# Dealing the state products of a linear-attention scan out among its narrow score products

## The chip, the cores and the metric

One core of a Trainium2 chip runs one program. The time is the device time of one execution in microseconds (us); the median of three executions of the kernel before is 1815.48 us (1814.99 to 1817.98). A separate, profiled execution gives the trace that every row below comes from.

The engines are named as in the profile: PE is TensorE's matmul, PEld its weight load, DVE is VectorE, ACT is ScalarE, POOL is GpSimd, SP is SyncE (it issues most transfers). An entry that ends in "q" (DVEq) is the sequencer of that engine.

## What is computed

The program is one inference step of a two-layer decoder: a gated linear attention layer, then a sparse attention layer, each with a feed-forward block. Only the scan of the first layer matters here. For each of its four heads (key width 128, value width 256, 512 prompt tokens) the reference runs over chunks of tokens:

```python
def step(S, xs):
    qc, kc, vc, gc = xs
    b = jnp.cumsum(gc, axis=2)
    o_inter = jnp.einsum('bhck,bhkv->bhcv', qc * jnp.exp(b), S)
    ...
    a = jnp.einsum('bhik,bhjk,bhijk->bhij', qc, kc, decay)
    o = o_inter + jnp.einsum('bhij,bhjv->bhiv', a, vc)
    S_new = jnp.exp(b_last[:, :, 0, :, None]) * S + jnp.einsum('bhck,bhcv->bhkv', kc * jnp.exp(b_last - b), vc)
    return S_new, o
```

The scores `a` need a decay between every pair of tokens; the state update is one product of decayed keys with values for each chunk.

## The kernel before

The kernel uses chunks of 128 tokens, so a head has four (`TT` = 4). A chunk's scores are built in eight column strips of 16 queries (`NSUB` = 8, `SUB` = 16), because the decays of a strip are taken from a middle token of it. Strip s multiplies a 128 x 16(s+1) block of decayed keys with 16 columns of decayed queries: 32 narrow products in a head, which the trace records as 64, since an f32 product is done in two. The four products of the state update of a head are 128x128 by 128x256 (recorded as eight).

All engines walk one hand-written list, and each does its own part of every word in it:

```python
GLA_STEPS = [... ("kt0 at0 vb0 da2 u0 xp2 kt1 at1 vb1 db2 st0 "
                  "o0 vb2 u1 xq2 dq2 sq0 om0 nr0 vb3 da3 xp3 st1 "
                  "o1 kt2 at2 db3 vb4 u2 xq3 sq1 om1 vb5 nr1 kt3 at3 dq3 vb6 st2 "
                  "hr0 o2 sq2 vb7 u3 om2 nr2 dd0 dt0 dm0 st3 o3 sq3 om3 nr3").split()]
```

The words that matter, with the lines that appear in the rows (the number is the head, or for `vb` the decode sequence):

- `kt`: PE transposes the four chunks of decayed keys (L2725); ACT copies them out (L1257), which signals `kt_ready`. The state update needs that copy as its weights.
- `at`: PE clears the bank with a product of zeros (L2731) and does the 64 narrow records (L2738). DVE then masks the scores (L1917).
- `u`: PE waits for `kt_ready` and for a free slot 0 and does the four state products (L2747). DVE folds them into the running state (L1929, L1931).
- `vb`: PE first does the small products of the decode sequence before (L2714), then spreads one decode sequence's value row over the partitions (L2770); ACT has scaled the decode state (L1311); DVE adds the two (L1971) and frees the slot.
- `da`: DVE computes exponents for a later head (L1888, L1891, L1897, ten instructions). `xp`: ACT takes their exponentials (L1183 to L1185). `db`: DVE and POOL multiply them with queries and keys (L1904, L1905, and L934 on POOL).
- `o`: PE computes the head's output (L2758, L2761), ACT copies it (L1267). `sq`, `om`, `nr`: ACT squares it (L1286), PE takes the mean square (L2791), ACT, DVE and POOL normalise (L1301, L1796, L1981).

Four PSUM slots are handed out in the order of the list: `at` uses slot 3, `u` slot 0, `o` slot 1; `kt`, `vb` and `om` take turns on slot 2, so each of these starts only when the reader of the previous one has freed it. The waits that matter are therefore: PE's `kt1` behind DVE's `vb0`; PE's `kt2` behind DVE's `vb3`; PE's `om1` behind DVE's `vb4`. On ACT the copy `kt1` stands behind `xp2`, and that behind DVE's `da2`; the copy `kt2` stands behind `xp3` and the copy of `o1`, and these behind DVE's `da3`.

After the last head PE does twenty products of zeros and then the output projection of the layer; everything after that follows from when this begins.

Of the kernel before, what the change touches and what calls it, by code (L numbers as in the profile page):

```python
# [32 lines left out]
TT = NP // 128  # L33
# [3 lines left out]
GH, DK, DV = 4, 128, 256  # L37
# [65 lines left out]
def trunk(nc, ins, outs):  # L103
    ctx = ExitStack()
    with ctx:
# [34 lines left out]
        identb = carve("identb", 64).bitcast(BF16)  # L140
        zerosb = carve("zerosb", 256).bitcast(BF16)
# [42 lines left out]
        gv = carve("gv", 5 * D).rearrange("p (t n) -> p t n", n=D)  # L184
# [42 lines left out]
        kdt2 = cols("hT", 2 * D, 2 * NP).rearrange("p (s c k) -> p s c k", s=2, c=TT)  # L227
# [235 lines left out]
        kt_ready = sem("kt_ready")  # L463
# [223 lines left out]
        def claim(eng, name, i=None, n=0):  # L687

            s, k = where(name, i, n)
            if not isinstance(k, int) or k > 0:  # L690
                eng.wait_ge(free[s], k)
            return slot[s], full[s]
# [1921 lines left out]
        def _(pe):  # L2614
            mm = nc.tensor.matmul
# [18 lines left out]
            for c in range(DC):  # L2634
                if c % (DC // 2) == 0:
                    pe.wait_ge(x_in[c // (DC // 2)], 16)
                ps, fu = claim(pe, ("xt", c))
# [22 lines left out]
            ps, fu = claim(pe, "grank")  # L2660
# [24 lines left out]
            for h in range(GH):  # L2685
                ps, fu = claim(pe, ("gate", h))
# [3 lines left out]
            for n in range(20):  # L2690
# [4 lines left out]
                ps, fu = claim(pe, ("gv", n))  # L2695
                for k in range(DC):
                    high, rest = gw_high2[:, q % 2, k, :], gw_rest2[:, q // 2, k, 256 * (q % 2):256 * (q % 2) + 256]
                    for hp, w in ((0, high), (0, rest), (1, high)):
                        last = mm(ps[0:rows, 0, 0:256], gh_part[hp][:, k, 128 * t:128 * t + rows], w,  # L2699
                                  start=k == 0 and w is high and hp == 0, stop=k == DC - 1 and hp == 1)  # L2700
# [18 lines left out]
            for what, h in GLA_STEPS:  # L2719
                if what == "kt":  # L2720

                    pe.wait_ge(gdec_ready, h + 1)
                    ps, fu = claim(pe, ("kt", h))
                    for c in range(TT):
                        last = nc.tensor.transpose(ps[:, 0, 128 * c:128 * c + 128], kd2[:, h % 2, 128 * c:128 * c + 128], ident)  # L2725
                    last.then_inc(fu, 1)
                elif what == "at":

                    pe.wait_ge(kp_ready, h + 1)
                    ps, fu = claim(pe, ("at", h))  # L2730
                    mm(ps[:, 0, :], identb, zerosb, start=True, stop=False, skip_group_check=True)  # L2731
                    if h == 0:
                        mm(ps[:, 1, :], identb, zerosb, start=True, stop=False, skip_group_check=True)
                    for c in range(TT):
                        for s in range(NSUB):
                            w = SUB * (s + 1)
                            i0 = 128 * c + SUB * s
                            last = mm(ps[0:w, 0, i0:i0 + SUB], kp2[:, h % 2, KOFF[s] + w * c:KOFF[s] + w * c + w],  # L2738
                                      qp2[:, h % 2, i0:i0 + SUB], start=False, stop=c == TT - 1 and s == NSUB - 1,
                                      skip_group_check=True)  # L2740
                    last.then_inc(fu, 1)
                elif what == "u":

                    pe.wait_ge(kt_ready, h + 1)
                    ps, fu = claim(pe, ("u", h))
                    for c in range(TT):
                        last = mm(ps[:, c // 2, 256 * (c % 2):256 * (c % 2) + 256], kdt2[:, h % 2, c, :],  # L2747
                                  gv[:, c, DV * h:DV * h + DV], start=True, stop=True)
                    last.then_inc(fu, 1)
                elif what == "o":  # L2750
                    pe.wait_ge(at_ready, h + 1)
                    pe.wait_ge(st_ready, h + 1)
                    pe.wait_ge(qe_ready, h + 1)
                    ps, fu = claim(pe, ("o", h))
                    for v in range(2):
                        for c in range(TT):
                            o = ps[:, v, 128 * c:128 * c + 128]
                            last = mm(o, gv[:, c, DV * h + 128 * v:DV * h + 128 * v + 128], at2[:, h % 2, c, :],  # L2758
                                      start=True, stop=c == 0)
                            if c:  # L2760
                                last = mm(o, sT[:, h % 2, c - 1, 128 * v:128 * v + 128],  # L2761
                                          qe2[:, h % 2, 128 * c:128 * c + 128], start=False, stop=True)
                    last.then_inc(fu, 1)
                elif what == "vb":

                    if h:
                        decode_out(h - 1)
                    ps, fu = claim(pe, ("vb", h))
                    for a in range(2):
                        last = mm(ps[:, a, :], sel_part[:, h, :], gvd_part[0:40, 512 * a:512 * a + 512], start=True, stop=True)  # L2770
                    last.then_inc(fu, 1)
                elif what == "dd":
                    decode_out(NS - 1)
                elif what == "dt":
                    ps, fu = claim(pe, ("dt", 0))
                    pe.wait_ge(ogd_ready, 1)
                    for v in range(2):
                        last = nc.tensor.transpose(ps[:, 0, 128 * v:128 * v + 128], od_rows[:, 128 * v:128 * v + 128], ident)
                    last.then_inc(fu, 1)
                elif what == "dm":  # L2780
                    pe.wait_ge(osq_ready, GH)
                    ps, fu = claim(pe, ("dm", 0))
                    for v in range(2):
                        last = mm(ps[:, 0, 0:GH * NS], C("mean_v"), osq_d[:, GH * NS * v:GH * NS * v + GH * NS],
                                  start=v == 0, stop=v == 1)
                    last.then_inc(fu, 1)
                elif what == "om":
                    pe.wait_ge(osq_ready, h + 1 + (h == GH - 1))
                    ps, fu = claim(pe, ("om", h))
                    for v in range(2):  # L2790
                        last = mm(ps[:, 0, :], C("mean_v"), osq[:, v, :], start=v == 0, stop=v == 1)  # L2791
                    last.then_inc(fu, 1)
            for n in range(DC):
# [11 lines left out]
                ps, fu = claim(pe, ("gout", n))  # L2805
# [123 lines left out]
            for what, n in steps():  # L2929
                kind, j = chunks[n]  # L2930
                if what == "z":
                    pe.wait_ge(pw_rest_ready, n + 1)
                    ps, fu = claim(pe, ("z", n))
# [4 lines left out]
                elif what == "nm":  # L2938
                    pe.wait_ge(z_ready, n + 1)
                    ps, fu = claim(pe, ("nm", n))  # L2940
                    dense(ps, lambda k: C("mean_h"), lambda k: sq4[:, n % 4, :], 1).then_inc(fu, 1)
                elif what == "sw":
                    pe.wait_ge(normed, turned[n] + 1)
                    ps, fu = claim(pe, ("sw", n))
                    dense(ps, lambda k: C("swap"), lambda k: z4[:, n % 4, :], 1).then_inc(fu, 1)
                elif what == "gt":
                    pe.wait_ge(pw_rest_ready, len(chunks) + 1)
                    ps, fu = claim(pe, ("gt", 0))
                    split_products(ps, [w[:, :, 0:48] for w in pw_part[0]], u_part).then_inc(fu, 1)
                elif what == "gates":  # L2950
                    pe.wait_ge(z_ready, len(chunks) + 1)
                    ps, fu = claim(pe, ("gates", 0))
                    for t in range(5):
                        rows = 128 if t < TT else NS
                        last = nc.tensor.transpose(ps[0:rows, 0, 48 * t:48 * t + 48], z4[0:48, 0, 128 * t:128 * t + rows],
                                                   ident[0:48, 0:48])
                    last.then_inc(fu, 1)
                else:
# [4 lines left out]
                    ps, fu = claim(pe, ("tok", n))  # L2963
# [394 lines left out]
```

## Time and profile before

| | |
|---|---|
| median of three executions | 1815.48 us (1814.99 to 1817.98) |
| the profiled execution, its own time | 1819.45 us |
| its span in the profile | 1817.5 us |
| instructions | 33516 |
| busy PE, PEld, DVE, ACT, POOL | 93%, 86%, 62%, 45%, 24% |
| the scan's part of the span | about 196 to 297 us |

The span is the time from the first to the last instruction of the profiled execution. The chain of waits follows the work that ended last backwards; a piece of another engine in it means that PE stood still for that engine. The granted clock is the share of TensorE's full 2.4 GHz that the chip allowed; it has two levels in this trace, 1.00 and 0.50 (1.2 GHz), and an average between them where a stretch holds both.

### The profile page before, as it was taken

What the parts mean: (1) busy time and instruction counts of PE and PEld (TensorE: products, weight loads), DVE (VectorE), ACT (ScalarE), POOL (GpSimd) and SP (SyncE); (2) the same over time, 40 slices, a digit from 0 to 9 for tenths busy, and PEclk for the clock granted to TensorE, in tenths of its full rate; (3) what the DMA queues carried; (4) which work ended last, traced back from release to release, by engine and by line L of the source; (5) the groups of instructions that cost most, each with busy time, mean ns of one, the idle gap of its engine ahead of it and who ended that gap; (6) DMA issues with size and microseconds to landing.
All of it is one profiled execution on the core that took longest, in us unless ns stands there. A gap on an engine that the chain in (4) does not pass through costs nothing.

```text
span 1817.5 us, 33516 instructions
## 1 busy us (share of the span) xinstructions
PE 1693.0 (93%) x13615; PEld 1561.8 (86%) x13615; DVE 1125.9 (62%) x1718; ACT 826.0 (45%) x1371; POOL 442.7 (24%) x376
## 2 busy tenths in 40 slices
PE   7999988999999998999789898898988999999997
PEld 6989866999999997999788797676764999999997
DVE  6071366776767675476776764787723686757673
ACT  4253254452635352333455544676753352626261
POOL 4345225100000003445222221587922200000000
PEclk9999779999999999999999899799998999999999
DMA  4212122312313232331321210001285132222221
GB/s 178 93 48 93 50 99 96 140 53 88 140 47 138 75 114 97 112 122 47 117 105 47 93 59 1 1 2 48 78 340 233 51 123 106 94 93 92 92 92 47
DMA packets 26149, 170.15 MB, mean 94 GB/s; under 512 B 2154, under 2 KB 13978, under 8 KB 16234
## 3 DMA queue, kind: packets, MB, share of 16 engines
q1 hardware_dynamic: 23434, 133.31, 19.6%
q0 software_dynamic: 2592, 35.13, 5.2%
q8 instruction: 86, 1.41, 0.3%
q14 instruction: 37, 0.30, 0.1%
HBM read 156.26 MB, written 12.17 MB: 93 GB/s over the span
## 4 chain that ended last, share of the span: by engine, by line
PE 74%; DVE 12%; ACT 8%; issue 3%; POOL 1%; DMA 0%; ACTq 0%; DVEq 0%; SPq 0%; PEldq 0%
PE slot L2890 19%; PE slot L2655 16%; PE slot L2819 14%; PE slot L3007 3%; PE slot L2842 3%; PE slot L2738 2%; PE slot L2624 2%; ACT phase L1695 2%; PE slot L3015 2%; PE slot L2985 1%; PE slot L3145 1%; POOL phase L1070 1%; DVE xt_rest L2384 1%; PE slot L2699 1%; PE slot L3205 1%
## 5 line engine op out<-in xcount | busy, mean ns | idle before, releaser
L2819 PE MATMUL slot<-h_high,w_high 128*128 128x260 f32 x784 | 222.0, 283 | 1.7 <-DVE normed_x L2190 1.7
L2819 PE MATMUL slot<-h_high,w_rest 128*128 128x260 f32 x784 | 221.6, 283 | 0.0
L2819 PE MATMUL slot<-h_rest,w_high 128*128 128x260 f32 x784 | 221.3, 282 | 0.0
L2890 PE MATMUL slot<-u_high,w_high 128*128 128x260 f32 x1024 | 206.7, 283 | 0.0
L2890 PE MATMUL slot<-u_rest,w_high 128*128 128x260 f32 x1024 | 205.7, 282 | 0.0
L2890 PE MATMUL slot<-u_high,w_rest 128*128 128x260 f32 x1024 | 205.4, 282 | 0.0
L2890 PEld LDWEIGHTS slot<-u_high,w_rest 128*128 128x128 f32 x1024 | 157.9, 188 | 0.0
L2890 PEld LDWEIGHTS slot<-u_high,w_high 128*128 128x128 f32 x1024 | 157.4, 188 | 0.5
L2890 PEld LDWEIGHTS slot<-u_rest,w_high 128*128 128x128 f32 x1024 | 157.6, 188 | 0.0
L1070 POOL TENSOR_SCALAR phase<-phase 128x128 f32<-128x128 f32 (+3 forms) x128 | 140.8, 1116 | 47.5 <-DVE phase L1805 47.1
L1012 POOL TENSOR_TENSOR pw_rest<-weights,pw_high 128x1024 fp32r<-128x1024 f32 x18 | 43.4, 2410 | 442.7 <-ACT pw_high L1332 426.3
L2819 PEld LDWEIGHTS slot<-h_high,w_high 128*128 128x128 f32 x784 | 147.8, 189 | 3.2 <-DVE normed_x L2190 2.3
L2819 PEld LDWEIGHTS slot<-h_high,w_rest 128*128 128x128 f32 x784 | 147.5, 188 | 0.0
L2819 PEld LDWEIGHTS slot<-h_rest,w_high 128*128 128x128 f32 x784 | 147.5, 188 | 0.0
L1386 ACT ACTIVATE w_high<-weights 128x1024 fp32r<-128x1024 f32 x64 | 67.8, 1059 | 106.0 <-PE slot L2890 90.6
L2248 DVE TENSOR_TENSOR normed_x<-slot,base 128x520 f32<-128x520 f32 x64 | 44.7, 699 | 109.6 <-PE slot L2890 109.3
L3007 PE MATMUL slot<-xt_high,w_high 128*128 128x256 f32 x256 | 78.2, 305 | 12.4 <-DVE xt_rest L2384 9.9
L2112 DVE TENSOR_TENSOR w_rest<-weights,w_high 128x1024 fp32r<-128x1024 f32 x64 | 78.2, 1222 | 12.0 <-ACT w_high L1386 8.9
L2384 DVE TENSOR_TENSOR xt_rest<-phase,xt_high 128x768 fp32r<-128x768 f32 (+1 forms) x80 | 66.9, 837 | 16.7 <-ACT xt_high L1616 16.5
L1601 ACT ACTIVATE phase<-slot 128x256 f32<-128x256 f32 (+1 forms) x80 | 28.9, 362 | 104.7 <-PE slot L2985 77.3
L1695 ACT ACTIVATE phase<-slot,phase 128x128 f32<-128x128 f32 (+3 forms) x128 | 66.4, 524 | 19.4 <-ACT phase L1709 9.8
L3007 PE MATMUL slot<-xt_rest,w_high 128*128 128x256 f32 x256 | 72.4, 283 | 0.0
(455 smaller groups left out, 4614.7 us busy)
## 6 DMA issues: line engine op xcount, KB each, us to landing
weights<-in_wt SPq DMA_DIRECT2D x47, 2048.0 KB, 8.0
weights<-in_state SPq DMA_DIRECT2D x2, 2048.0 KB, 8.4
out<-weights SPq DMA_DIRECT2D x2, 2048.0 KB, 8.4
weights<-in_w SPq DMA_DIRECT2D x2, 2048.0 KB, 8.7
out<-phase SPq DMA_DIRECT2D x6, 512.0 KB
x_rows<-residual SPq DMA_DIRECT2D x1, 2080.0 KB, 6.7
residual<-x_rows SPq DMA_DIRECT2D x1, 2080.0 KB, 10.6
phase<-in_x_prompt SPq DMA_DIRECT2D x2, 1024.0 KB, 7.0
```

The source lines that it names most:

```text
L1012: nc.gpsimd.tensor_tensor(rest[:, :, :], ring[:, t % 2, :, 128 * (n % 4):128 * (n % 4) + 128], high[:, :, :].bitcast(F32), ALU.subtract).t ...
L1070: last = nc.gpsimd.tensor_scalar(rows, rows, small[:, 8 * (n % 4) + 6 + a:8 * (n % 4) + 7 + a], None, ALU.mult)
L1386: nc.scalar.activation(homes[DOWN_HOME[n % 4]][0][:, :, :], ring[:, s, :, 128 * (n % 4):128 * (n % 4) + 128], ACT.Copy).then_inc(w_high_re ...
L1695: ins_ = nc.scalar.activation(pst[:, n % PST, a, 0:w], scores[:, a, :], ACT.Exp, scale=HD ** -0.5, bias=small[:, 8 * (n % 4) + a:8 * (n % ...
L2112: nc.vector.tensor_tensor(rest[:, :, :], ring[:, s, :, 128 * (n % 4):128 * (n % 4) + 128], high[:, :, :].bitcast(F32), ALU.subtract).then_ ...
L2248: nc.vector.tensor_tensor(halves(gx), tok(ps), halves(rstd_sq), ALU.mult).then_inc(scale_ready, 1)
L2384: nc.vector.tensor_tensor(xt_rest[i % 3][:, 0:w], xt_raw[sp % 2][:, 0:w], xt_high[i % 3][:, 0:w].bitcast(F32), ALU.subtract).then_inc(xt_d ...
L2655: last = mm(ps[0:w.shape[2], a, 0:HT], w[:, k, :], m[:, k, HT * a:HT * a + HT], start=n == 0 and w is high and m is x_high, stop=n == DC - ...
L2819: last = mm(bank, weights[w][:, KH * half + k, :], h_part[m][:, of_h, k, :], start=start and k == 0 and w == 0 and m == 0, stop=k == KH - ...
L2842: last = mm(ps[:, a, 0:HT], w[:, c, :], m[a], start=c == 0 and w is high and m is x_high, stop=c == DC - 1 and w is rest)
L2890: last = mm(ps[:, a, 0:HT], w[:, k, :], m[:, k, HT * a:HT * a + HT], start=k == 0 and w is high and m is x_high, stop=k == DC - 1 and w is ...
L3007: last = mm(psh[:, c, 256 * half:256 * half + 256], w1_part[wp][:, 8 * half + sp, 128 * c:128 * c + 128], xt_part[xp][b][:, 256 + 256 * ha ...
```

## The change

The four state products of a head leave their place in the list (PE no longer does anything at the word `u`; DVE still does its part there) and go into the head's `at`: the first chunk's scores, then the two waits (`kt_ready`, slot 0), then each later chunk's scores followed by the state product of the chunk before, then the last state product. In every chunk, behind the fourth strip, one product of zeros of 128x128 by 128x512 in bf16 is added into the score bank; it changes no value.

```diff
                     mm(ps[:, 0, :], identb, zerosb, start=True, stop=False, skip_group_check=True)
                     if h == 0:
                         mm(ps[:, 1, :], identb, zerosb, start=True, stop=False, skip_group_check=True)
+                    def update(c):
+
+                        return mm(ps_u[:, c // 2, 256 * (c % 2):256 * (c % 2) + 256], kdt2[:, h % 2, c, :],
+                                  gv[:, c, DV * h:DV * h + DV], start=True, stop=True)
+
                     for c in range(TT):
                         for s in range(NSUB):
                             w = SUB * (s + 1)
...
                             last = mm(ps[0:w, 0, i0:i0 + SUB], kp2[:, h % 2, KOFF[s] + w * c:KOFF[s] + w * c + w],
                                       qp2[:, h % 2, i0:i0 + SUB], start=False, stop=c == TT - 1 and s == NSUB - 1,
                                       skip_group_check=True)
+                            if s == 3:
+                                mm(ps[:, 0, :], identb, zerosb, start=False, stop=False, skip_group_check=True)
+                        if c == 0:
+                            pe.wait_ge(kt_ready, h + 1)
+                            ps_u, full_u = claim(pe, ("u", h))
+                        else:
+                            update(c - 1)
                     last.then_inc(fu, 1)
-                elif what == "u":
-
-                    pe.wait_ge(kt_ready, h + 1)
-                    ps, fu = claim(pe, ("u", h))
-                    for c in range(TT):
-                        last = mm(ps[:, c // 2, 256 * (c % 2):256 * (c % 2) + 256], kdt2[:, h % 2, c, :],
-                                  gv[:, c, DV * h:DV * h + DV], start=True, stop=True)
-                    last.then_inc(fu, 1)
+                    update(TT - 1).then_inc(full_u, 1)
```

The list of words, the slots and the programs of DVE, ACT, POOL and SP are the same.

## Rows read from the trace of the kernel before

**Rows 1.** The page: busy PE, and its granted clock in 40 slices of the span.

```profile
PE 1693.0 (93%) x13615; PEld 1561.8 (86%) x13615; DVE 1125.9 (62%) x1718; ACT 826.0 (45%) x1371; POOL 442.7 (24%) x376
...
PEclk9999779999999999999999899799998999999999
```

**Rows 2.** The chain of waits, heads 0 and 1: start us, us, what.

```profile
197.64 8.07 PE slot L2738 x64
205.70 1.15 PE slot L2770 x2
206.85 3.71 PE slot L2747 x8
210.56 0.85 PE slot L2725 x4
211.42 0.43 PE slot L2731
211.84 6.64 PE slot L2738 x64
```

**Rows 3.** The timeline of PE: start us, us; in brackets the idle time before and what ended it.

```profile
227.84 1.99 PE L2747 MATMUL slot<-phase,normed_x 128*128 128x256 f32 x8
231.20 1.98 PE L2791 MATMUL slot<-phase,base 128*128 128x512 f32 x4 [1.37 <-ACT phase L1286]
...
283.65 1.96 PE L2791 MATMUL slot<-phase,base 128*128 128x512 f32 x4 [1.47 <-DVEq L1974]
```

**Rows 4.** Stretches: us, PE, PEld, DVE, ACT, POOL busy, granted clock, DMA share, GB/s.

```profile
199.10:205.70 6.60, 6.60 (x49) 6.28 (x45) 0.00 (x0) 1.91 (x3) 0.00 (x0) 0.50 0.48 153
212.80:216.10 3.30, 3.30 (x40) 3.13 (x39) 1.99 (x5) 3.05 (x3) 0.00 (x0) 1.00 0.03 5
238.10:240.50 2.40, 0.00 (x0) 0.01 (x1) 2.22 (x5) 0.00 (x0) 0.00 (x0) 0.90 0.00 0
242.10:251.00 8.90, 8.90 (x64) 8.46 (x62) 2.68 (x7) 5.89 (x9) 2.93 (x6) 0.50 0.63 208
253.70:257.10 3.40, 3.40 (x9) 2.25 (x8) 3.15 (x6) 2.23 (x4) 0.89 (x1) 0.50 0.89 357
```

**Rows 5.** The timeline of DVE: vb0 and da2, then db3.

```profile
206.89 1.66 DVE L1971 SCALAR_TENSOR_TENSOR weights<-slot,phase,weights 128x256 f32<-128x256 f32 x4 [0.46 <-PE slot L2770]
208.77 0.69 DVE L1888 TENSOR_TENSOR phase<-phase 128x512 f32<-128x512 f32 x1 [0.22 <-DVE weights L1971]
...
209.98 3.03 DVE L1897 TENSOR_TENSOR phase<-phase 128x64 f32<-128x64 f32 x8
...
252.03 1.43 DVE L1904 TENSOR_TENSOR phase<-phase 128x512 f32<-128x512 f32 x1 [0.21 <-DVE normed_x L1917]
253.38 1.75 DVE L1905 TENSOR_TENSOR phase<-phase 128x512 f32<-128x512 f32 x1
```

**Rows 6.** The timeline of ACT: start of xp2, then the copies kt1, kt2, kt3.

```profile
213.05 0.63 ACT L1183 ACTIVATE phase<-phase 128x512 f32<-128x512 f32 x1 [12.02 <-DVE phase L1897]
...
216.12 0.58 ACT L1257 ACTIVATE normed_x<-slot 128x512 f32<-128x512 f32 x1
...
249.06 0.60 ACT L1257 ACTIVATE normed_x<-slot 128x512 f32<-128x512 f32 x1 [0.18 <-ACT phase L1267]
...
263.08 0.60 ACT L1257 ACTIVATE normed_x<-slot 128x512 f32<-128x512 f32 x1 [3.40 <-PE slot L2725]
```

**Rows 7.** The chain of waits, heads 2 and 3.

```profile
240.53 1.09 PE slot L2725 x4
...
242.04 9.04 PE slot L2738 x64
...
256.92 2.06 PE slot L2791 x4
...
262.42 0.63 PE slot L2725 x4
...
263.26 8.62 PE slot L2738 x64
```

## The prediction

> **What bounds the kernel now.** I read the page first: PE is busy 93% of the span, so time is PE's, and its granted clock is low in one place early on, the two slices that hold the scan [rows 1]. Then I read the scan in three views. The chain of waits shows that nearly all of it is PE's own work, the narrow scores above all: 8.07 us in head 0, 6.64 in head 1 [rows 2], 9.04 and 8.62 in heads 2 and 3 [rows 7]. The stretches show why these differ: with the clock at 1.00 they go at 40 records in 3.30 us, at 0.50 at 49 in 6.60 [rows 4]. The timelines of DVE and ACT show something the chain does not: when the copied keys, without which no state product can start, are really there [rows 5, 6]. On that the forecast rests.
>
> **What is removed.** The state products of heads 0 and 2 are on the chain, 3.71 us in head 0 [rows 2], at half clock. Those of heads 1 and 3 are not: head 1's take 1.99 us [rows 3], and behind them PE still stands idle 1.37 us for ACT before the mean square; behind head 3's it stands idle 1.47 us for DVE [rows 3]. Taking these two away saves nothing, and putting them among the scores, which are on the chain, costs their full time.
>
> **Prices.** At half clock: a chunk's sixteen score records 9.04 x 16/64 = 2.26 us [rows 7], a product of zeros 0.43 (the one that clears the bank), four state products 3.71 [rows 2]. At full clock: 16 x 3.30/40 = 1.32 [rows 4], zeros 0.22 (half of 0.43, estimated), state products 1.99 [rows 3]. No row shows narrow and wide products in turn; the separate prices, simply added, are the upper end, the full-clock prices the lower.
>
> **The new wait.** After its first chunk PE now waits for ACT's copy of the keys and for slot 0, with the rest of the scores, the decode products, vb and, in head 1, the output product queued behind it; DVE waits for the scores and for vb, ACT for the output. Slot 0 is free in time. The copy is not, in two heads:
> - Head 1: ACT's copy runs at 216.12 to 216.70 though PE had turned the keys by 211.4, because it stands behind xp2, which began at 213.05 when DVE's da2 ended [rows 2, 6]. And da2 began at 208.77, directly behind DVE's vb0, which ended at 208.55 [rows 5]. So the copy is ready 8.15 us after vb0 ends; PE's turning of the keys, which also waits for vb0's slot, can begin about 0.2 after it ends. From there to the copy is 7.95 us. Before, the scores covered this; now only their first chunk does.
> - Head 2: kt2 begins at 240.53 and its copy ends at 249.06 + 0.60 = 249.66, which is 9.13 us [rows 6, 7]. The scores used to run right through it, to 251.08.
> - Heads 0 and 3: no wait. In head 3 ACT copies at 263.08, while PE is still at the first chunk [rows 6, 7].
>
> **Which clock.** The scores of heads 0, 2 and 3 ran at 0.50 almost throughout [rows 4]. Before head 2's, PE stood idle from 238.1 to 240.5; that stretch already ends below 1.00 [rows 4]. The new waits come just behind narrow work and last longer than that idle time (in head 1 about 7.95 - 0.85 - 0.43 - 2.69 = 4.0 us), so I take half clock after them. A stretch of nothing but state products, 253.7 to 257.1, was still at 0.50 [rows 4], so a mix with fewer wide products should not lift the clock at once. For heads 0 and 3 I take half clock too, as their own scores had it.
>
> **The sum**, step by step in the profiled execution:
> - Head 0, from the first score to kt1. Before: 210.56 - 197.64 = 12.9 [rows 2]. After: 8.07 + 4 x 0.43 + 3.71 + 1.15 (vb0), then kt1 must wait 1.9 for DVE's vb0 (1.66 and the release [rows 5]), which the state products used to hide: 16.5. That is +3.6 (full clock: 4 x 1.54 + 1.99 + 0.58 + 1.9 = 10.6, -2.3).
> - Head 1, from kt1 to the last product of at1. Before: 211.84 + 6.64 - 210.56 = 7.9 [rows 2]. After: 7.95 to the copy, then three chunks, 3 x 2.69, and 3.71: 19.7. That is +11.8 (full clock from there: 7.95 + 3 x 1.54 + 1.99 = 14.6, +6.6).
> - Head 2, likewise from kt2. Before: 242.04 + 9.04 - 240.53 = 10.55 [rows 7]. After: 9.13 + 11.8 = 20.9. That is +10.4 (full clock: 15.7, +5.2).
> - Head 2, on to the mean square om1. Before 256.92 - 251.08 = 5.8 [rows 7]. Taking the state products away does not give back 3.71: om1 needs the slot that DVE frees after vb4, and DVE was late itself, since db3 took 1.43 and 1.75 there against 0.69 for an instruction of the same size [rows 5]. POOL's half of db3 will be over by then, so db3 is short; decode products and vb4 on PE (2.1) and vb4 on DVE (1.9) leave 4.0. That is -1.8.
> - Head 3, from kt3. Before: 263.26 + 8.62 - 262.42 = 9.5 [rows 7]. After: 0.85 + 0.43 + 4 x 2.69 + 3.71 = 15.7. That is +6.3 (full clock: 0.63 + 0.22 + 4 x 1.54 + 1.99 = 9.0, -0.5).
>
> The sum is 3.6 + 11.8 + 10.4 - 1.8 + 6.3 = +30.3 us; with full clock everywhere but in the waits +7.2. No transfer is moved: SP's queue and POOL's have the same order, and POOL's state stores only follow their states. What follows the scan shifts as a whole; its twenty products of zeros hide the same normalisation as before. Not in the sum are the three mean squares (about 2 us each at full clock [rows 3, 7]), which may now meet half clock: up to 2 us more each.
>
> The rows of the scores show PEld busy nearly as long as PE (8.46 of 8.90 us [rows 4]): the narrow products go at the pace of their weight loads. The Trainium skill (TensorE: Matmul & The Clock Gate, "Step-by-step: what each phase is for") says that the next product's weights are loaded while a product runs. By that rule each of the 32 added or moved wide products would hide one narrow load, at most 32 x 0.14 = 4.5 us, and the sum would be about +26; I keep the plain sum, since the row of the state products has its loads overlapped already.
>
> The profiled execution took 1819.45 us, 4.0 above the median and 2.0 above its own span; the difference is laid on the median: 1815.5 + 30 = 1845 us.
>
> **Rivals.**
> - *The clock stays up.* The wide products and zeros keep the array busier, so chunks run at full clock from the end of each wait on. Price: the +7.2 above, so 1823 us. For it: at full clock 40 score records take half the time of 49 at half [rows 4]. Against it: idle time ahead of two of the heads. Half-way cases (one or two heads at full clock) lie between 1823 and 1845. The Trainium skill (TensorE: Matmul & The Clock Gate, "Part 1: The HAM clock gate") says that the chip sets the clock by how busy PE has been, and that activity releases the throttle; by that rule, if the mix counts as busy, this rival holds.
> - *Faster: the keys are in time.* Place: the wait between first and second chunk of heads 1 and 2. If the copy arrives within the first chunk there (2.4 us after kt starts at full clock, against 7.95 and 9.13 in the rows) and the clock stays up, the heads give -2.3, 9.0 - 7.9 = +1.1, 9.0 - 10.55 - 1.8 = -3.4 and -0.5, together -5.1: 1810 us. It needs DVE's and ACT's order to be other than the rows show, and nothing in the change touches it.
> - *The zeros do nothing for the clock* and only cost: that is inside the forecast, 16 x 0.43 = 6.9 us of its 30.
>
> **How the numbers follow.** The forecast at half clock has 0.75 with its own range 1837 to 1853; half-way cases 0.12; the full-clock rival 0.09; the faster one 0.02, and 0.02 for a gain and a loss that cancel. About 0.2% (3.6 us) is what a measurement of this kernel can tell from no change. So slower 0.96, within it 0.02, faster 0.02. The range is 1832 to 1854: below it lie the full-clock rival and part of the half-way cases, and its top adds the mean squares and a longer interleaved chunk.
>
> **What would show it.** In the changed trace: PE idle inside the scores of heads 1 and 2 only, 3 to 6 us each, ended by ACT's L1257; DVE's L1897 and ACT's L1185 right before that copy; granted clock 0.50 behind both waits; om1 released by DVE's L1974; PE idle for ACT or DVE before om0 and om2 grown by about 2 us. No idle time there, or chunks of 1.5 to 2 us at clock 1.00, would make me wrong.

## The result and the profile after

The changed kernel takes 1844.1 us (median of six executions, 1841.97 to 1848.62), the kernel before on the same chip 1817.98 us (1814.99 to 1820.84). The ratio is 1.0161, with a 95% interval of 1.0143 to 1.0180: slower by 26 us. Forecast were 1845 us, with a range of 1832 to 1854. In the profiled execution (1842.78 us) the span grew from 1817.5 to 1840.8 us.

The page of the changed kernel, busy time and granted clock in 40 slices:

```profile
PE 1698.2 (92%) x13631; PEld 1559.2 (85%) x13631; DVE 1124.9 (61%) x1718; ACT 825.6 (45%) x1371; POOL 441.9 (24%) x376
...
PEclk9999666999999999999999899799998999999999
```

PE's busy time grew by only 5.2 us of the 23.3, so most of the loss is PE standing still. Three slices are at 0.6 where two were at 0.7 [rows 1]. The scan alone, up to the end of its twenty zeros, says the same without what else changed in the span (us, busy PE, PEld, DVE, ACT, POOL, granted clock, DMA share, GB/s; the kernel before, then the changed one):

```profile
196.00:302.00 106.00, 94.13 (x545) 69.14 (x546) 58.66 (x98) 46.19 (x73) 31.56 (x27) 0.73 0.30 104
```

```profile
196.00:328.00 132.00, 103.93 (x558) 69.31 (x559) 55.56 (x95) 46.17 (x73) 31.06 (x27) 0.66 0.24 83
```

It grew by 26 us, of which 9.8 are busy time of PE and 16.2 idle time.

The timeline of PE in the changed kernel (start us, us; idle time before it and what ended it in brackets): heads 1 and 2, and the mean squares om0 and om2. L2743 are the scores, L2747 the zeros, L2736 the dealt state products, L2796 the mean squares:

```profile
211.02 1.08 PE L2725 MATMUL slot<-base,phase 128*128 128x128 f32 x4 [1.90 <-DVEq L1974]
...
219.02 0.83 PE L2743 MATMUL slot<-phase 128*16 128x16 f32 x8 [3.90 <-ACT normed_x L1257]
219.78 0.61 PE L2747 MATMUL slot<-base 128*128 128x512 bf16 x1
...
221.51 1.20 PE L2736 MATMUL slot<-phase,normed_x 128*128 128x256 f32 x2
...
242.38 3.07 PE L2796 MATMUL slot<-phase,base 128*128 128x512 f32 x4 [3.30 <-ACT phase L1286]
...
252.78 0.63 PE L2725 MATMUL slot<-base,phase 128*128 128x128 f32 x4 [2.29 <-DVEq L1974]
...
261.96 0.83 PE L2743 MATMUL slot<-phase 128*16 128x16 f32 x8 [5.65 <-ACT normed_x L1257]
...
309.93 3.75 PE L2796 MATMUL slot<-phase,base 128*128 128x512 f32 x4 [3.39 <-DVEq L1974]
```

Here are the two new waits, 3.90 and 5.65 us in the middle of the scores, each ended by ACT's copy of the keys; and kt1 has a new wait of 1.90 us for DVE's vb0. The idle times before om0 and om2, which the state products of heads 1 and 3 used to shorten, have grown to 3.30 and 3.39 us from 1.37 and 1.47 [rows 3]. What stands behind head 1's wait for the keys is in the chain of waits (start us, us, what):

```profile
209.16 1.67 DVE weights L1971 x4
...
212.34 2.96 DVE phase L1897 x8
215.32 0.63 ACT phase L1183
...
216.47 2.01 ACT phase L1185
218.48 0.49 ACT normed_x L1257
...
219.02 0.83 PE slot L2743 x8
...
222.71 0.76 PE slot L2743 x8
223.47 0.54 PE slot L2747
224.01 1.28 PE slot L2743 x8
...
230.80 0.97 PE slot L2714 x8
...
273.75 0.97 PE slot L2714 x8
...
277.77 3.42 PE slot L2796 x4
...
284.63 1.09 PE slot L2725 x4
...
300.44 0.92 PE slot L2714 x8
...
324.20 4.32 PE slot L2645 x20
328.52 5.76 PE slot L2655 x48
```

DVE's vb0, its exponents, ACT's exponentials and then the copy: the same row of work that stood in [rows 5, 6], but now on the chain. For the last two steps below, the same chain of the kernel before:

```profile
271.88 0.97 PE slot L2714 x8
...
297.07 4.88 PE slot L2645 x20
301.95 1.06 PE slot L2655 x9
```

Stretches of the changed kernel within the scores (us, busy PE, PEld, DVE, ACT, POOL, granted clock, DMA share, GB/s), two of head 0, then heads 1, 2 and 3:

```profile
197.30:202.10 4.80, 4.80 (x53) 4.08 (x52) 0.00 (x0) 3.27 (x6) 0.00 (x0) 1.00 0.92 306
202.20:207.90 5.70, 5.70 (x25) 3.98 (x24) 0.69 (x1) 0.00 (x0) 0.00 (x0) 0.50 0.01 3
219.10:230.70 11.60, 11.60 (x59) 8.76 (x59) 0.69 (x1) 1.69 (x4) 6.20 (x8) 0.50 0.04 13
262.00:273.70 11.70, 11.70 (x63) 8.84 (x66) 1.59 (x3) 6.15 (x12) 4.36 (x5) 0.50 0.00 0
286.10:300.40 14.30, 14.30 (x81) 11.16 (x84) 4.62 (x5) 3.78 (x7) 0.68 (x1) 0.50 0.01 2
```

Heads 1 and 2 behind their waits and head 3 run wholly at half clock, wide products and all; head 0 keeps full clock until 202.

### The profile page after: what moved, and what is told of

Its sections match the earlier page's. It is cut to its first block, busy times and chain, and to the rows that moved or that the text cites. A ratio compares the mean times of both kernels' runs of the same rounds, so it can differ in the third digit from the quotient of the medians.

```text
span 1840.8 us, 33548 instructions
## 1 busy us (share of the span) xinstructions
PE 1698.2 (92%) x13631; PEld 1559.2 (85%) x13631; DVE 1124.9 (61%) x1718; ACT 825.6 (45%) x1371; POOL 441.9 (24%) x376
## 4 chain that ended last, share of the span: by engine, by line
PE 73%; DVE 13%; ACT 9%; issue 3%; POOL 2%; DMA 1%; ACTq 0%; DVEq 0%; SPq 0%; PEldq 0%; POOLq 0%
PE slot L2895 19%; PE slot L2655 16%; PE slot L2824 14%; PE slot L3012 3%; PE slot L2847 3%; PE slot L2624 2%; PE slot L3020 2%; ACT phase L1695 2%; PE slot L2743 1%; POOL phase L1070 1%; PE slot L2990 1%; DVE phase L1897 1%; DVE xt_rest L2384 1%; PE slot L2699 1%; PE slot L3150 1%
## 5 line engine op out<-in xcount | busy, mean ns | idle before, releaser
L2384 DVE TENSOR_TENSOR xt_rest<-phase,xt_high 128x768 fp32r<-128x768 f32 (+1 forms) x80 | 66.6, 833 | 16.5 <-ACT xt_high L1616 16.2
## 6 DMA issues: line engine op xcount, KB each, us to landing
residual<-x_rows SPq DMA_DIRECT2D x1, 2080.0 KB, 10.4
```

The lines of the kernel that those rows point to most:

```text
L2384: nc.vector.tensor_tensor(xt_rest[i % 3][:, 0:w], xt_raw[sp % 2][:, 0:w], xt_high[i % 3][:, 0:w].bitcast(F32), ALU.subtract).then_inc(xt_d ...
```

## The experiments

The theory under test: the change loses by (a) waits for the copied keys in heads 1 and 2, (b) the place of the state products, (c) zeros paid at half clock, and (d) half clock itself, which the mixture does not lift. The rivals: the waits only cover other lateness; the zeros hold the clock; dealing is good once nothing waits. Each run is compared with runs of the kernel before on its own chip.

| run | median us | before on that chip | ratio (95%) |
|---|---|---|---|
| changed kernel | 1844.1 | 1818.0 | 1.0161 (1.0143 to 1.0180) |
| e1 without zeros | 1839.9 | 1815.8 | 1.0149 (1.0102 to 1.0196) |
| e2 zeros alone | 1817.5 | 1815.8 | 1.0015 (1.0004 to 1.0027) |
| e3 keys first | 1839.1 | 1815.8 | 1.0135 (1.0117 to 1.0154) |
| e4 order alone | 1817.6 | 1815.8 | 1.0015 (1.0002 to 1.0028) |
| e5 keys first, no zeros | 1834.2 | 1816.2 | 1.0086 (1.0059 to 1.0114) |
| e6 block behind the scores | 1827.6 | 1816.2 | 1.0053 (1.0035 to 1.0070) |
| e7 held clock, two heads dealt | 1819.5 | 1816.2 | 1.0005 (0.9983 to 1.0026) |
| e8 held clock, none dealt | 1807.5 | 1816.2 | 0.9944 (0.9925 to 0.9963) |
| e9 held clock, all dealt | 1822.2 | 1817.4 | 1.0027 (1.0006 to 1.0048) |
| e10 held clock, waits kept | 1832.7 | 1817.4 | 1.0094 (1.0062 to 1.0126) |
| e11 as e8 without filler | 1823.5 | 1817.4 | 1.0035 (1.0012 to 1.0058) |
| e12 as e8, filler alone | 1813.5 | 1817.4 | 0.9979 (0.9960 to 0.9998) |

**e1, the zeros taken out of the changed kernel.**

```diff
-                            if s == 3:
-                                mm(ps[:, 0, :], identb, zerosb, start=False, stop=False, skip_group_check=True)
```

> The changed kernel without its products of zeros (they change no value). Theory (the waits for the copied keys and half clock cost the time, the zeros only add): 14 of the 16 zeros lie on the chain, 0.40 us each at half clock, the two in the first chunks of heads 1 and 2 lie under the waits; so 5.6 us faster than the changed kernel, about 1838.5 us, with the waits of heads 1 and 2 each 0.4 us longer. Rival (the zeros hold TensorE's clock up where it matters): head 0, which ran its first chunks at full clock, falls back to half clock and to 13.5 us, and the gain is under 3 us.

1.0% to 2.0% slower than before, which does not part it from the changed kernel. Its trace does better: from kt to the last state product heads 1, 2 and 3 take 18.75, 19.94 and 13.69 us where the changed kernel takes 19.71, 20.90 and 15.73 (start of kt to start of the next product behind the scores). Head 0 takes 12.90 instead of 11.65, the direction that the rival gave: with the zeros it had run two chunks at full clock. Whether the zeros held it there is not shown, since e2 and e3 below, with the same zeros, have head 0 at half clock from the first score on. What a product of zeros costs at half clock can be read from one chunk, in the changed kernel 0.76 + 0.54 + 1.28 = 2.58 us (222.71 to 225.29 in the chain above) and in e1:

```profile
223.90 2.26 PE slot L2743 x16
```

So it is 0.32 us, less than the 0.40 expected and the 0.43 of the prediction. Without them heads 1 to 3 get back 0.96, 0.96 and 2.04 us (part of the last is head 3's kt, here still at full clock), and head 0 loses 1.25.

**e2, the zeros alone**, the same two lines added to the kernel before.

> The kernel before with the four products of zeros in each head's scores, the state products left in their place. Theory (narrow products with these zeros still meet half clock): up to 16 x 0.43 = 6.9 us slower than before, about 1823 us. Rival (the zeros keep the clock up): scores at full clock are 64 x 0.083 + 4 x 0.22 = 6.2 us a head against 8.07, 6.64, 9.04 and 8.62, so 7.6 us faster, about 1809 us.

Slower by 0.04% to 0.27%, some 2 or 3 us: neither. In its trace the four heads' scores have granted clocks of 0.50, 0.69, 0.53 and 0.59, in the kernel before 0.59, 0.76, 0.50 and 0.54. From the first score to the next product they take 10.3, 8.2, 10.1 and 9.2 us, together 5.4 more than in [rows 2, 7], or 0.34 for each product of zeros. So one product of zeros in a chunk bought no full clock in this execution; why the median lost less than 5.4 us is not shown.

**e3, the keys first**: the changed kernel with another list. ACT copies the keys of heads 1 and 2 before xp2 and xp3, DVE does the states of head 0 before da2, which frees slot 0.

```diff
-                     ("kt0 at0 vb0 da2 u0 xp2 kt1 at1 vb1 db2 st0 "
-                      "o0 vb2 u1 xq2 dq2 sq0 om0 nr0 vb3 da3 xp3 st1 "
-                      "o1 kt2 at2 db3 ...
+                     ("kt0 at0 vb0 u0 da2 kt1 xp2 at1 vb1 db2 st0 "
+                      "o0 vb2 u1 xq2 dq2 sq0 om0 nr0 vb3 da3 st1 "
+                      "o1 kt2 xp3 at2 db3 ...
```

> The changed kernel with the list of words reordered for ACT and DVE: the copies of the turned keys of heads 1 and 2 ahead of the exponentials xp2 and xp3, and DVE's states of head 0 ahead of its exponents da2, which frees slot 0 early. Theory (the waits are in ACT's and DVE's order): PE has no idle time inside the scores; heads 1 and 2 take 0.85 + 0.40 + 4 x 2.69 + 3.71 = 15.7 us from kt at half clock instead of 19.8 and 21.0, so 9.3 us faster than the changed kernel, about 1835 us. If without the idle time the clock also stays up, these heads take 9 to 10 us and the time is 1822 us. Rival (the waits only cover other lateness, of slot 0 or of later words): under 3 us faster.

The waits are gone and heads 1 and 2 take 15.73 and 14.92 us from kt: 4.0 and 6.0 less, as worked out. The median is 5 us below the changed kernel's, not 9.3, and with the two intervals the difference (0.26%) could be near nothing or near 9 us, so the time alone does not part the theory from the rival. The profiled execution, the slowest of five, shows what can eat the rest: its head 0 is at half clock from the first score on and takes 16.10 us where the changed kernel's took 11.65, and behind head 3's state products it needs 6 us more up to the twenty zeros (30 against 24). The mean granted clocks of its other four executions, 0.947 to 0.950, lie on the whole below the changed kernel's 0.949 to 0.953, which points the same way; in which heads is not known. Two stretches of this kernel, heads 1 and 0, the same columns as above:

```profile
217.60:231.80 14.20, 13.87 (x76) 11.05 (x77) 5.31 (x12) 6.22 (x9) 6.08 (x9) 0.50 0.01 2
...
198.70:212.90 14.20, 13.87 (x76) 11.09 (x76) 0.69 (x1) 1.69 (x4) 0.00 (x0) 0.50 0.26 84
```

PE is busy for 13.87 of 14.20 us, never waits, and still has half clock. So the waits cost these two heads 10 us, and the clock does not come back when they go.

**e4, the same list in the kernel before.**

> The kernel before with the same reordered list, as a control for the run with the keys first. Theory (the moved words are off the chain in the kernel before): within 2 us of before, 1818 us. Rival (the later exponentials of heads 2 and 3 make their keys late): 2 to 5 us slower.

0.02% to 0.28% slower: the list is close to neutral, so e3 speaks of the waits and not of the list.

**e5, keys first and no zeros**: e3's list with e1's edit.

> The keys-first version of the changed kernel, without the products of zeros (they change no value). Theory (half clock in all four heads; each zero is paid): 16 x 0.43 = 6.9 us faster than with them, about 1832 us. What is left over the kernel before is then the state products' place and the clock. Rival (the zeros keep some of the heads at full clock): no faster than with them, or slower.

By the medians 5 us below e3, by the ratios 9 (0.49%), where 6.9 were expected; the intervals do not part these, and sixteen times 0.32 us would be 5. With waits and zeros gone it is still 0.6% to 1.1% slower than before.

**e6, the block behind the scores**: in the kernel before, the state products stay together but move into `at`.

```diff
-                elif what == "u":
-
                     pe.wait_ge(kt_ready, h + 1)
                     ps, fu = claim(pe, ("u", h))
```

> The kernel before with the four state products of each head as one block right behind its scores, ahead of the decode products; nothing dealt out, no zeros, the list as before. Theory (part of the loss is the place alone): in heads 1 and 3 the products were hidden and now cost 3.7 us each at half clock; in heads 0 and 2 what was hidden under them, DVE's vb, now shows, 1.9 us each; the key copies come just in time. Sum 11 us slower than before, about 1827 us. Rival (only waits inside the scores, dealing and zeros cost): within 3 us of before.

1827.6 us, as forecast: the place alone costs 11 us by the medians, 6 to 13 by the interval. In the trace the parts are there too: from kt0 to kt1, kt1 to kt2, kt2 to kt3 and kt3 to the twenty zeros it takes 1.5, 3.9, 1.8 and 4.2 us more than the kernel before, where 1.9, 3.7, 1.9 and 3.7 were expected. From kt to the last state product all four heads take 12.6 to 13.5 us, at a granted clock of 0.50 (0.56 in head 0). e5 and e6 differ in dealing and in the list; their intervals overlap, so what dealing costs beyond the place is not settled here.

**e7 to e12, versions that hold the clock.** All zeros add nothing to any value. The base is e8: the kernel before with e3's list and

```diff
                 if what == "kt":
 
+                    if h != 1:
+                        zero_products(claim(pe, ("at", h))[0], 8)
                     pe.wait_ge(gdec_ready, h + 1)
...
                         for s in range(NSUB):
+                            if s in ((2, 4, 6) if not dealt else (2, 4, 6) if c == 0 else (4,)):
+                                mm(ps[:, 0, :], identb, zerosb, start=False, stop=False, skip_group_check=True)
```

In e8 `dealt` is false for every head. e7 deals the state products of heads 0 and 2 as the change does, with one product of zeros instead of three in chunks that have a state product with them. e9 deals all four heads, with the filler ahead of every kt and two products of zeros in such chunks. e10 is e9's design in the changed kernel's own list, with 20 and 26 products of zeros put into the waits of heads 1 and 2. e11 and e12 are e8 with one of its two additions left out.

> A version meant to stay at full clock: the reordered list; state products dealt out in heads 0 and 2 alone (heads 1 and 3 keep theirs where idle time hides them); eight products of zeros in PE's idle time ahead of kt in heads 0, 2 and 3; three products of zeros in each chunk that has no state product with it, one in the others. The zeros change no value. Theory (what dealing lacks is full clock from the start of the scores): heads 0 to 3 at full clock from kt take 8 to 9.5 us, and vb, decode and output behind heads 1 and 3 run at full clock too, 3.6 and 2.5 us less; about 10 us faster than before, 1806 us. Rival (narrow products lose the clock whatever stands between them): as the changed kernel without its waits, 15 to 20 us slower than before.

Between the two: ten executions lie from 1808.4 to 1823.4 us. In the profiled one, heads 0 and 3 kept full clock from kt on (9.51 and 8.70 us), and head 1, the only one without filler, lost it behind an idle time of 1.90 us for DVE's vb0 and took 14.00. Head 2, with filler and dealt products, lost it part of the way through its scores (0.75 over them) and took 11.81. Stretches of e7's scores, heads 0 and 1:

```profile
200.90:209.30 8.40, 8.40 (x79) 6.67 (x78) 0.69 (x1) 2.00 (x5) 0.00 (x0) 1.00 0.12 38
212.90:225.90 13.00, 13.00 (x76) 9.91 (x75) 5.22 (x13) 6.43 (x9) 4.21 (x7) 0.52 0.01 2
```

> The same, but no state product dealt out at all: all four heads have three products of zeros in each chunk and their state products in the old place. Theory (zeros alone can hold the clock, and dealing then adds little): state products of heads 0 and 2 take 2.0 instead of 3.7 us; 7 to 9 us faster than before, about 1808 us. Rival: the zeros only cost, 12 x 0.43 us a head at half clock, up to 20 us slower.

As the theory had it: 0.37% to 0.75% faster than before, 9 us. Stretches of e8, the scores of its four heads and the whole scan:

```profile
199.40:207.20 7.80, 7.80 (x76) 6.16 (x76) 0.00 (x0) 1.95 (x5) 0.00 (x0) 1.00 0.34 108
210.90:218.80 7.90, 7.90 (x77) 6.25 (x76) 5.32 (x13) 4.03 (x5) 0.00 (x0) 1.00 0.01 2
238.10:245.90 7.80, 7.80 (x77) 6.16 (x76) 3.41 (x9) 6.06 (x9) 1.10 (x3) 1.00 0.81 269
257.50:265.40 7.90, 7.90 (x77) 6.26 (x76) 3.93 (x3) 2.19 (x5) 0.00 (x0) 1.00 0.05 18
196.00:292.00 96.00, 85.26 (x612) 56.74 (x613) 57.92 (x96) 46.20 (x73) 32.94 (x27) 0.98 0.33 115
```

The scores with twelve products of zeros take 7.9 us, hardly less than the 8.07 to 9.04 us without them at half clock [rows 2, 7]. The gain lies in what stands behind: nearly everything in the scan is at full clock (0.98 over all), and the state products of heads 0 and 2 cost 1.99 us instead of 3.71.

> State products dealt out in all four heads as in the change, with the reordered list, eight zeros ahead of every kt, three zeros in each first chunk and two in the others. Theory (dealing costs by its place even at full clock: products of heads 1 and 3 no longer hidden, DVE's vb showing in heads 0 and 2): clock at full through the scan, from kt to the end of at 0.65 + 0.22 + 64 x 0.083 + 9 x 0.22 + 1.99 = 10.1 us in each head, and about 5 us slower than the undealt version that held the clock, so about 1813 us. Rival (dealing is free or better at full clock): 1807 us or less. Third way: the mixture loses the clock again, and the time is 1820 us or more.

The third way, by its median: 5 us slower than before; the fastest of its ten executions is 1815.8 us. The profiled one (1817.6 us) shows the theory and the third way side by side. Its heads 1 to 3 are at full clock and take 10.22 us each from kt, as forecast, against 8.70 in e8: 1.5 us more, for 1.99 us of state products with three zeros fewer. Heads 0 and 2 of e8 pay their 1.99 us later, but from kt0 to kt1 e9 still takes 13.2 us against 11.8; so in this trace dealing costs on the chain even at full clock. And the clock is lost in the gaps that the moved products leave, for one from 231.7 to 238.4. Stretches of e9, head 1's scores and that gap:

```profile
214.60:224.00 9.40, 9.34 (x80) 7.01 (x81) 6.00 (x14) 5.53 (x7) 0.53 (x2) 1.00 0.01 2
...
231.70:238.40 6.70, 5.26 (x13) 1.80 (x14) 3.71 (x8) 3.99 (x7) 0.67 (x1) 0.50 0.00 0
```

> The changed kernel in its own order, waits included, but with zeros to keep the clock: eight ahead of every kt, 20 and 26 inside the waits of heads 1 and 2, three in each first chunk, two in the others. This is the prediction's rival of a clock that stays up. Theory: it stays at full clock, heads 1 and 2 take 7.95 + 3 x 1.76 + 1.99 = 15.2 us and 16.4 us from kt, and the time is about 11 us over the dealt version without waits: 1823 us, as the rival was priced. If the clock falls all the same: 1835 to 1845 us.

Heads 1 and 2 took 15.43 and 16.95 us at a granted clock of 1.00, as priced (15.2 and 16.4), which is 5.2 and 6.7 more than in e9: what the waits cost at full clock. By the medians, on the same chip, e10 is 10.5 us over e9, where 11 were expected. The time is 15 us over before, not 5: e9 itself came out 9 us higher than expected, and here head 0 fell to 0.61 and took 15.79 us. That the change would still have lost with the clock up throughout is an estimate from these waits; no run held it throughout. Stretches of e10, heads 1, 2 and 0:

```profile
219.70:233.70 14.00, 13.94 (x100) 9.04 (x101) 3.99 (x8) 5.35 (x8) 6.75 (x9) 1.00 0.03 10
254.50:270.50 16.00, 15.04 (x105) 9.60 (x107) 4.09 (x10) 10.82 (x17) 6.05 (x8) 1.00 0.39 131
199.10:213.70 14.60, 14.13 (x80) 10.42 (x80) 0.69 (x1) 3.22 (x6) 0.00 (x0) 0.61 0.18 57
```

> The undealt version that held the clock, without the eight zeros ahead of kt in heads 0, 2 and 3. Theory (the clock is lost in the idle time ahead of kt, and three zeros in a chunk keep but do not bring it back): at least two of the heads at half clock, 12 x 0.43 us of zeros in each of those, so 10 us or more slower than with the filler: 1818 us or more. Rival (the zeros in the scores are enough): 1807 us.

> The same version with the eight zeros ahead of kt, but none within the chunks. Theory (narrow products alone lose the clock): falls within the scores of every head, two or three us later than in the kernel before; heads take 7 to 8.5 us, state products and outputs behind them meet half clock in part; 1811 to 1815 us. Rival (the filler is all that matters): scores at full clock take 64 x 0.083 = 5.3 us, and the time falls to 1797 us.

e11 is slower than before and 16 us above e8. In its trace heads 0 and 1 stay at 1.00 (8.92 and 8.70 us), then the clock is lost right behind kt2, which follows 2.46 us of idle time, and heads 2 and 3 take 14.01 and 14.99. e12 is 1813.5 us, the time that was forecast but not by the way that was: the clock was to fall within every head's scores, and only in head 2 does it (0.61, 7.7 us). Heads 0 and 1 get through theirs at full clock in 5.3 us and head 3 nearly so (0.96, 5.5), and the clock falls right behind. Filler and zeros are both needed for e8. Stretches of e11, heads 1 and 2, and of e12, head 1:

```profile
209.10:217.00 7.90, 7.68 (x75) 6.26 (x76) 5.31 (x13) 4.03 (x5) 0.00 (x0) 1.00 0.01 2
236.30:249.40 13.10, 12.88 (x75) 10.01 (x76) 3.40 (x9) 10.88 (x17) 6.04 (x8) 0.52 0.47 159
```

```profile
211.20:216.50 5.30, 5.30 (x64) 5.00 (x64) 5.01 (x13) 1.71 (x2) 0.00 (x0) 1.00 0.02 3
```

## Why the prediction was right

Step by step, from the chain and the timeline of the profiled executions:

| step | forecast us | measured us | from |
|---|---|---|---|
| head 0, first score to kt1 | +3.6 | +0.8 | 211.02 - 197.32 = 13.7 against 12.9 |
| head 1, kt1 to the last product of at1 | +11.8 | +11.9 | 230.80 - 211.02 = 19.8 against 7.9 |
| from there to kt2 | 0 | -0.1 | 252.78 - 230.80 = 22.0 against 22.05 |
| head 2, kt2 to the last product of at2 | +10.4 | +10.4 | 273.75 - 252.78 = 21.0 against 10.55 |
| from there to om1 | -1.8 | -1.8 | 277.77 - 273.75 = 4.0 against 5.8 |
| om1 to kt3 | not in the sum | +1.4 | 284.63 - 277.77 = 6.9 against 5.5 [rows 7] |
| head 3, kt3 to the last product of at3 | +6.3 | +6.3 | 300.44 - 284.63 = 15.8 against 9.5 |
| from there to the twenty zeros | 0 | -1.4 | 23.8 against 25.2 |
| the twenty zeros | 0 | -0.6 | 4.32 against 4.88 |

These add up to 26.9 against a forecast of 30.3. The first score came 0.3 us earlier, and behind the scan the span lost another 3.3 us of its length (1512.3 us from the output projection to its end, against 1515.6), which leaves the 23.3. Nothing behind the scan was changed in any run, and from the start of the twenty zeros on the fourteen traces differ by 10 us (1512.4 to 1522.7), so the 3.3 us say nothing about the change.

That 1844.1 lies so near 1845 is in part luck. The forecast laid 30 us on a median of 1815.5; measured were 26 us on one of 1818.0. The misses in the table, head 0's 2.8 us above all, partly cancel.

**The sum as it was written.** It has fourteen products of zeros on the chain (4 + 3 + 3 + 4), so the 6.9 us that the prediction gives them, sixteen times 0.43, is 6.0 by its own terms, and 4.5 by the 0.32 us measured with e1. The three mean squares that it left out of the sum, with up to 2 us more each, took 3.07, 3.40 and 3.75 us, 1.1 to 1.8 more than before. For the clock of head 3's scores it names [rows 4], which show heads 0 and 2; in the same trace head 3 had 0.54, so the reading holds.

**The waits** were where and as long as said: 3.90 and 5.65 us, against 4.0 worked out for head 1, with DVE's vb0 and exponents and ACT's exponentials ahead of them. e3 shows that they are waits for ACT's order: 10 us less in these two heads of its trace when it is changed, though only 5 in the median. PE's idle time before om0 and om2 grew by 1.9 us each, as said.

**Half clock** behind the waits held. From the copy to the end head 1 took 230.80 - 219.02 = 11.8 us, the plain sum of the separate prices. Its parts were not at their prices: each of the three products of zeros was 0.11 us cheaper (0.32), and the four state products were together 0.26 dearer (1.04 + 1.04 + 1.89 = 3.97). The Trainium skill (TensorE: Matmul & The Clock Gate, "Step-by-step: what each phase is for") says that the next product's weights are loaded while a product runs. The zeros fit that rule, 0.11 us each where the prediction estimated 0.14 by it; the sum does not show the gain, since the state products lost about as much.

**Head 0** is the term that was mis-sized. I took the half clock of its own scores before; in the trace it stayed at 1.00 until 202.1, three microseconds longer than in the stretch of [rows 4], and the step cost 0.8 us, not 3.6. So its first two chunks showed what the prediction had named as a sign of being wrong. Why it stayed up is open. In e1, without the zeros, it fell at about 199.2; but in e2 and e3, with the same zeros, kt0 itself was slow already (0.84 and 1.03 us where the changed kernel has 0.63), and e3's head 0 took 16.10 us from kt, all at half clock.

**Hidden state products.** That those of heads 1 and 3 were hidden, and those of 0 and 2 half hidden behind DVE, was confirmed by e6: moved without dealing, waits or zeros they cost the 11 us worked out for it, and head by head nearly the expected parts of it.

**The rivals.** Full clock from the waits on was priced at +7.2 us. e10 shows it at work in heads 1 and 2, with the heads' own times as priced, but it could not be had throughout, so the +7.2 itself was not measured. The keys were not in time, and nothing was faster. The Trainium skill (TensorE: Matmul & The Clock Gate, "Part 1: The HAM clock gate") says that activity releases the throttle; the mixture was not lifted out of half clock in the changed kernel or in e3 (0.50 in the stretches shown), while in e8 the clock stayed up (0.98 over the scan) where zeros fill both the idle time and the scores.

## What to carry to other kernels

Before moving work earlier on the busiest engine, look up on the other engines' timelines when its inputs are really ready: an input that comes late costs nothing while other work covers it, and stands on the chain the moment that work is queued behind its wait. Work that sits in an idle gap is free there; among work that is on the chain it costs its full time, and it leaves the gap behind. Where narrow products lose TensorE's clock, filling the idle time ahead of them and the scores themselves with products of zeros gave the gain here (0.56%, 0.37% to 0.75%) that dealing useful work out did not.

## What the runs showed of the hardware

The same products, narrow scores with three products of zeros in each chunk, ran at either clock: in e11 head 1 went through at 1.00 in 7.9 us and head 2 at 0.52 in 13.1, in e7 head 3 at 1.00 and head 1 at 0.52. Head 2 of e11 and head 1 of e7 still began at full clock; it fell within two microseconds of the start of kt and stayed at 0.50 to the end of the scores. In e3, with fewer zeros, the half clock lasted for stretches in which PE was busy for 13.87 of 14.20 us. I had expected the clock to follow the work within a head. An idle time of 1.90 us ahead of kt went before its loss in e7, and 2.46 us in e11; but 2.43 us ahead of kt0 in the same e11 did not, so the length of the idle time alone does not decide. The timeline of PE in e11, kt0 and kt2:

```profile
196.51 0.63 PE L2725 MATMUL slot<-base,phase 128*128 128x128 f32 x4 [2.43 <-DVE phase L1953]
...
235.44 0.63 PE L2725 MATMUL slot<-base,phase 128*128 128x128 f32 x4 [2.46 <-DVEq L1974]
```

Two DVE instructions of head 2 (L1904, L1905) that had taken 1.43 and 1.75 us [rows 5] took 0.69 and 0.68 in the changed kernel, where POOL's half of the same step no longer ran at that time; the forecast's -1.8 us for om1 rests on that, and was met. The other traces bear it out: wherever this pair ran beside POOL's L934, for one in e8 and e9, its instructions took 0.88 to 1.76 us and POOL's eight 6.5 to 7.0, and wherever it did not, 0.68 or 0.69 and 6.0 to 6.1. POOL in the kernel before, then POOL and DVE in the changed one:

```profile
248.07 6.52 POOL L934 TENSOR_TENSOR phase<-phase 128x64 f32<-128x64 f32 x8 [11.15 <-ACT phase L1185]
```

```profile
260.32 6.04 POOL L934 TENSOR_TENSOR phase<-phase 128x64 f32<-128x64 f32 x8 [11.14 <-ACT phase L1185]
```

```profile
272.80 0.69 DVE L1904 TENSOR_TENSOR phase<-phase 128x512 f32<-128x512 f32 x1 [0.21 <-DVE normed_x L1917]
```
